# Moving and resizing the filler matmuls that stand at the phase boundaries of a two-block kernel

## What was changed

The counts and the places of the filler matmuls change, and nothing else does. The start of the first mixer gets 36 for 30. The fillers at the end of the two mixers (4 and 8) are gone. The first expert phase gets 20 for 14 and 6 for 4 near its start; the second gets 10 for 8. The 26 at the end of the first expert phase are gone, and 32 stand at the start of the second mixer, ahead of its transposes.

```diff
@@ -390,7 +390,7 @@
             pe.wait_ge(s_ident, 1)
-            keep_busy(c, pe, 4, 30)
+            keep_busy(c, pe, 4, 36)
             pe.wait_ge(s_n, 2)
@@ -613,7 +613,6 @@
             mm.then_inc(c.s_lg, 1)
-            keep_busy(c, pe, 7, 4)
 
@@ -1449,7 +1448,7 @@
                 x.pe_transposes(pe)
-                keep_busy(c, pe, 7, 14)
+                keep_busy(c, pe, 7, 20)
             else:
                 residual()
 
@@ -1478,7 +1477,7 @@
             gather()
-            keep_busy(c, pe, 7, 4 if x is not None else 8)
+            keep_busy(c, pe, 7, 6 if x is not None else 10)
 
@@ -1554,8 +1553,6 @@
             combine()
-            if not last:
-                keep_busy(c, pe, 5, 26)
 
@@ -2094,6 +2091,7 @@
         @block.tensor
         def _(pe):
 
+            keep_busy(c, pe, 5, 32)
             for tt in range(TT):
                 pe.wait_ge((s_n, s_n1)[tt], 1)
@@ -2371,7 +2369,6 @@
             mm.then_inc(c.s_lg, 1)
-            keep_busy(c, pe, 7, 8)
```

## The computation

```python
def first_block(x, ...):
    h = x
    for l in range(DEPTH):                                  # DEPTH = 1
        h = h + hybrid_mixer(rmsnorm(h, norm1_g[l]), ...)   # kernel: mixer1
        h = h + hier_moe(rmsnorm(h, norm2_g[l]), ...)       # kernel: moe, EXPERTS_1
    return rmsnorm(h, final_norm_g)

def second_block(x, c, ctx, c_ctx, ...):
    ...
        h_lat = rms_norm(x, norm1_g[l]) * (1.0 + sc1) + sh1
        h_ctx = rms_norm(ctx, norm1_g[l]) * (1.0 + csc1) + csh1
        mix_lat, mix_ctx = token_mixer(h_lat, h_ctx, ...)   # kernel: mixer2 (context part inside moe, EXPERTS_1)
        x = x + g1 * mix_lat
        h2 = rms_norm(x, norm2_g[l]) * (1.0 + sc2) + sh2
        x = x + g2 * hier_moe_2(h2, ...)                    # kernel: moe, EXPERTS_2
    return rms_norm(x, final_norm_g)

def reference(x, ...):
    return second_block(first_block(x, ...), ...)
```

## Where the time went without the edit

| what | before |
|---|---|
| median of three runs | 1596.74 us |
| the profiled execution: its own time, its span | 1598.37 us, 1596.6 us |
| mean granted clock of TensorE | 0.932 |
| TensorE (PE) busy | 1366.1 us, 86% |
| its weight loads (PEld) busy | 905.2 us, 57% |
| VectorE, ScalarE, GpSimd busy | 693.8, 248.2, 78.6 us |
| DMA | 528.56 MB, mean 331 GB/s |
| records of line 181 on PE | 188, from 1.6 to 1149.7 us |

### One profiled run, no edit

One profiled execution on the slowest core, in us unless ns is written; L12 is line 12 of the kernel. 1 busy time (PEld: TensorE's weight loads), 2 busy tenths in 40 slices (PEclk: granted clock), 3 DMA queues, 4 the chain that ended last, 5 costly groups with the idle time before them and its releaser, 6 DMA issues. The chain is left out here.

```text
span 1596.6 us, 27998 instructions
## 1 busy us (share of the span) xinstructions
PE 1366.1 (86%) x12070; PEld 905.2 (57%) x12070; DVE 693.8 (43%) x1842; ACT 248.2 (16%) x509; POOL 78.6 (5%) x122
## 2 busy tenths in 40 slices
PE   9999989988978978799999999999886656756666
PEld 8645556655645655488767748886443333333333
DVE  4634655222233433427687535652563233323324
ACT  2322231100001111133222113230200000000000
POOL 2401000000000000030000100000000000000000
PEclk9999999999989999899999999999998788788877
DMA  9955799999999999967522344474999999999995
GB/s 335 275 217 201 312 409 426 423 423 425 421 425 421 424 417 423 376 234 280 203 98 81 124 168 158 162 271 204 385 428 428 428 429 428 429 429 428 429 422 245
DMA packets 102378, 528.56 MB, mean 331 GB/s; under 512 B 8296, under 2 KB 27016, under 8 KB 76144
## 3 DMA queue, kind: packets, MB, share of 16 engines
q1 hardware_dynamic: 97280, 522.35, 81.0%
q0 software_dynamic: 2480, 4.28, 1.3%
q10 hardware_dynamic: 2496, 0.15, 0.1%
HBM read 525.69 MB, written 1.06 MB: 330 GB/s over the span
## 5 line engine op out<-in xcount | busy, mean ns | idle before, releaser
L1507 PE MATMUL ps<-weight_ring,e_xT 128*32 128x256 f32 x3456 | 251.4, 453 | 151.6 <-DMA weight_ring<-in_w_up_dram 94.2
L1507 PEld LDWEIGHTS ps<-weight_ring,e_xT 128*32 128x32 f32 x3456 | 136.6, 129 | 260.6 <-issue 215.4
L1750 DVE TENSOR_TENSOR e_g<-e_act_g,ps 128x128 f32<-128x128 f32 x64 | 24.9, 388 | 270.2 <-ACT e_act_g L1579 269.1
L1579 ACT ACTIVATE e_act_g<-ps 128x128 f32<-128x128 f32 x64 | 17.8, 278 | 600.1 <-PE ps L1507 600.1
L1748 DVE TENSOR_TENSOR e_act_g<-e_act_g,ps 128x128 f32<-128x128 f32 x32 | 9.2, 287 | 217.8 <-ACT e_act_g L1579 217.8
L1534 PE MATMUL ps<-weight_ring,e_gT 128*32 128x256 f32 x1536 | 93.3, 384 | 1.3 <-issue 0.6
L1507 PE MATMUL ps<-expert_set,e_xT 128*32 128x256 f32 x640 | 53.1, 504 | 45.0 <-DMA expert_set<-in_w_up_dram 45.0
L2272 PE MATMUL ps<-expert_set,weight_ring 128*128 128x256 f32 x384 | 84.2, 379 | 0.0
L2272 PEld LDWEIGHTS ps<-expert_set,weight_ring 128*128 128x128 f32 x384 | 73.0, 190 | 9.9
L1474 PE MATMUL ps<-e_y,e_GwT 32*128 32x256 f32 x1024 | 74.7, 406 | 1.8 <-DVE e_y L1782 1.2
L1466 PE MATMUL ps<-e_n,e_Gt 128*32 128x256 f32 x1056 | 72.8, 393 | 1.9 <-DVE e_Gt L1673 1.1
(11 more groups left out here) (572 smaller groups left out, 1925.0 us busy)
## 6 DMA issues: line engine op xcount, KB each, us to landing
weight_ring<-in_expert_w_dram SPq DMA_DIRECT2D x88, 2048.0 KB, 19.5
weight_ring<-in_w_in_dram SPq DMA_DIRECT2D x26, 2048.0 KB, 9.3
weight_ring<-in_w_gate_dram SPq DMA_DIRECT2D x19, 2048.0 KB, 33.4
weight_ring<-in_w_up_dram SPq DMA_DIRECT2D x19, 2048.0 KB, 37.9
weight_ring<-in_w_down_dram SPq DMA_DIRECT2D x18, 2048.0 KB, 39.4
weight_ring<-in_w_ada_dram SPq DMA_DIRECT2D x12, 2048.0 KB, 12.8
expert_set<-in_w_gate_dram SPq DMA_DIRECT2D x10, 2048.0 KB, 33.8
expert_set<-in_w_up_dram SPq DMA_DIRECT2D x10, 2048.0 KB, 38.3
```

Source lines behind the costliest of these rows:

```text
L1507: mm = pe.matmul(ps[32 * j:32 * j + 32, 4, 0:256].rearrange("p (w f) -> p w f", w=2), xT[:, k, :], w13[:, :, k, j * P:(j + 1) * P], start= ...
L1579: act.activation(act_g[:], ps[:, 4, 0:P], gated).then_inc(s_silu, 1)
L1750: dve.tensor_tensor(g[:], spread(act_g[:]), spread(ps[:, 4, P:2 * P]), ALU.mult).then_inc(s_g, 1)
```

## Expected

TensorE, busy without a gap behind the second mixer's barrier, was taken to absorb none of the fillers' delay. Terms +6.6 + 0.5 - 1.4 + 0.1 = +5.8 us gave 1602.5 us, range 1599.5 to 1605.0.

## Timing with the edit

Change in run time: +0.57%.

| what | before | after |
|---|---|---|
| median, five runs each | 1596.26 us | 1604.59 us |
| lowest, highest | 1594.09, 1598.37 | 1603.32, 1607.55 |
| span of the profiled execution | 1596.6 us | 1603.3 us |
| its own time | 1598.37 us | 1605.12 us |

The ratio is 1.0057, with a 95% interval of 1.0044 to 1.0070: the kernel became slower by 0.57%, or 9.1 us on a before of 1596.26 (the two medians of the table differ by 8.33). The two profiled spans differ by 6.7 us. The profiled execution of before is itself the slowest of its five, 2.1 us above their median.

What follows compares the result with a forecast made beforehand.

Steps and rivals of the forecast that it cites:

- the late start: Start of the second mixer: 32 new fillers take 7.5 us, so the transposes begin 6.6 us late and nothing absorbs it.
- the net effect of the clock: Behind the barrier into the second mixer: the same 1.7 us clock fall lands on fillers instead of transposes, no net change.
- The gain that did not come: Into the second expert phase: 8 dropped fillers free 1.85 us, 2 more later cost 0.45, so -1.4 us.
- The boundary into the first expert phase: 4 dropped fillers free 1.0 us; 6 more overshoot by 1.1 us, 2 more add 0.4 us: +0.5 us.
- The longer filler at the program's start: 6 more fillers delay the first transposes by 1.3 us, but the projection waits 1.28 us for weights anyway: +0.1 us.

## Review

### Why the prediction named the right cause and fell short on the size

The forecast was slower by 5.8 us; the kernel became slower by a ratio of 1.0057 (1.0044 to 1.0070), 9.1 us.

**The main cause.** The 32 filler matmuls, whose output nobody reads, put at the start of the second mixer stand ahead of its transposes in TensorE's stream. Before, the transposes started 9.29 us after the last combine of the expert phase; after, 17.92 us (688.66 - 670.74). Their input was ready from about 680 us on. Nothing in the mixer behind them takes the delay up: from the last combine to the last router matmul it took 472.07 us for 464.76. In the runs made to find the cause, timed against 1597.19 us for the kernel before, the kernel with this part of the change alone took 1605.71 us, ratio 1.0049 (1.0033 to 1.0066); with everything but this part 1597.64 us, ratio 0.9999 (0.9989 to 1.0009); with the 26 old fillers gone and no new ones 1599.34 us, ratio 1.0007 (0.9998 to 1.0017). That the fillers delay the transposes, and that the mixer has no slack to hide it, were both as predicted.

**Its size.** The prediction priced a filler at 0.23 us and the late start at 6.6 us. It put the net effect of the clock at nothing: a slow stretch that had cost 1.7 us on the transposes would cost the same on the fillers. The runs show 7.31 us in the whole change and 6.62 with this part alone, and the clock makes the difference. After more than 7 us of idle TensorE it had fallen before the first filler, not about 0.7 us into the work, and it came back 3.2 us after the barrier with this part alone and 4.7 us after it in the whole change. The same 32 fillers kept the transposes back for 8.76 and 9.44 us, where 32 times 0.23 is 7.4: 1.4 and 2.1 us for the slow clock, as an estimate. What the slow clock no longer took from the real work was not 1.7 but 1.3 us: from the first transposes to the second projection it took 31.10 us before and 29.77 in both these traces. So the net term, predicted as nothing, came to about 0.1 us with this part alone and 0.8 in the whole change. The Trainium skill, page "TensorE: Matmul & The Clock Gate", section "Part 1: The HAM clock gate", says that the number of slow matmuls at a kernel's start differs between runs of the same kernel. Here the same 32 fillers, at a boundary inside two kernels, differ in that way too.

**The gain that did not come.** This is the largest wrong term. The prediction gave 1.4 us back at the boundary into the second expert phase: 1.85 for the eight fillers dropped, as TensorE was the last engine at the barrier, less 0.45 for two more later. It did not say which engine is last once they are gone. The barrier gave 0.98 us and not 1.85, because even with the eight in place GpSimd's queue, in a drain of 2.09 us at the end of the phase, was done only 1.0 us before TensorE's. Without the eight it is the last one in all three kernels traced, and the barrier opened 2.25 to 2.27 us after TensorE's last matmul, where 1.40 us had passed after the last filler. What keeps GpSimd's drain that long is not shown. The rest went to the clock. With TensorE idle over the barrier the granted clock fell to 0.50, so the eight residual matmuls took 6.55 us for 3.67 and became what the one-hot matmuls waited for, which the prediction had given to VectorE: the first of them came 9.28 us after the last router matmul, for 9.24 before. From the last router matmul to the end it took 460.5 us for 460.6, so 1.4 us predicted came to 0.1. With only the eight dropped, in a single execution, the first one-hot matmul came at 8.26 us, since the clock was back sooner, and part was lost again to a second fall near 1157 us.

**The small terms.** The boundary into the first expert phase was put at +0.5 us and came to +0.07 (12.23 for 12.16): the barrier was about 0.9 us sooner and the longer fillers ended as the one-hots arrived. The longer filler at the program's start moved the last router matmul of the first mixer from 164.58 to 164.39 us; in the other executions without that edit it was 164.36 twice and 164.58 once, so it costs nothing that shows.

**What stays open.** The two traces differ by 6.7 us, the timing by 9.1 with an interval that begins at 7.0. The profiled execution of before was 2.1 us above the median of its five, and the two streaming expert phases vary between executions: the first took 493.6 to 495.5 us from its first expert to its last combine, the last 458.2 to 460.9 us from router to end over six kernels' traces. That is as large as the rest, but no run shows that it makes it up.

### What to carry to other kernels

A filler is free only where it ends before the data behind it arrive: compare its end (number times the measured time of one, at the clock that it will run at) with the moment the next real input is ready, not with the idle time of the phase. Fillers on the far side of a barrier that end after the input is ready are plain work in an in-order stream; here 32 of them cost 6.1 to 6.8 us, counted against the same kernel without them, and the slow stretch that they stood in for had cost 1.3 us. With no fillers on either side of that barrier, TensorE idle for 8.14 us, the second projection started no later than before (40.22 us after the last combine, for 40.39). Before removing the last work ahead of a barrier, check in the drain records which engine is then the last one, and what the first matmuls behind it cost at half clock: here 1.85 us of fillers dropped moved the barrier by 0.98 us.

### What the runs showed of the hardware

- The clock can fall with TensorE idle for about 2 us. In the kernel before, it was 1.00 through 6 us of fillers and 2.14 us of idle, and 0.50 from about 681.2, after the transposes had begun. With the eight dropped it fell at the end of a 2.26 us gap. With 1.40 us of idle at the same barrier it stayed at 1.00.
- When it falls differs between executions. In the three traces in which TensorE stood idle over the barrier into the second mixer it fell 1.7 (whole change), 3.7 (that part alone) and 4.4 us (no fillers on either side) after the last matmul had ended.
- Code that is the same can run with a fall or without one. A gap of 1.70 us ahead of the one-hots left the clock at 1.00 in the kernel before. With no fillers at the second mixer, and this boundary untouched, a gap of 1.71 us was followed by 0.50 between about 1148.2 and 1151.6. With only the fillers at the second mixer moved it was 0.50 between about 1152.8 and 1156.3. In both the first expert started 15.49 us after the last router matmul, for 13.88.
- The Trainium skill, page "TensorE: Matmul & The Clock Gate", section "Part 1: The HAM clock gate", has the level as binary, half or full. The windows here agree: one-microsecond windows show 0.50 or 1.00, and values between only where a switch falls inside.
- A queue's drain can outlast its engine's last counted instruction. At the barrier into the second expert phase GpSimd's drain took 2.09 us in all six traces, while at the barrier into the second mixer it took 0.03 us.
